# Expert value rows by a dense pass over the value table instead of row gathers

## The diff under test

The gathers of `v` and the mask are gone; `u` is still gathered. For each token `t` of a tile, VectorE makes two 128x128 matrices out of the token's 128 picks: `hot_b` has a one at the second key of each pick, `hot_a` has the pick's weight at its first key. TensorE multiplies them: the product is the token's 128x128 matrix of weights over all 16384 experts, and ScalarE copies it, four tokens at a time, into `G_rows`, which holds 256 tokens. For each 256 tokens (four passes `j`) SyncE streams the whole table `v` in 128 blocks of 128 rows through a ring of 5 slots, and TensorE multiplies each block densely, four 128x128x512 products a block, into four PSUM banks. `G_rows` takes the place of buffers that the mixer uses, so the three pieces of the mixer lie closer together, in steps 0 to 17; the building of the weight matrices has steps 19 to 22, 31 to 34, 43, 44, 49, 50, 59, 60, 65 and 66, and the passes have steps 23 to 30, 35 to 42, 51 to 58 and 67 to 74. Step 63 is the last with picks and dot products.

```diff
...
     URING = 8
-    VRING = 7
     WRING = 5
+    VRING = 5
+    ORING = 3
     BATCH = 4
-    NB = TOPK // BATCH
     AHEAD = 2
-    LEAD = 40
     NF_ALL = NT * PH
     NP = NT // 2
     N2 = 2 * P
     CHUNKS = 64
-    GROUP0 = (P + LEAD) // 4
-    LAST = 8 * NT + 13
-
-    Z_AT, G_AT, MIX0_AT, MIX1_AT = [None, 0, 14, 31], [None, 2, 16, 33], [None, 6, 21, 38], [None, 6, 23, 40]
-    READ0_AT, X1A_AT, X1B_AT = [None, 7, 22, 39], [None, 7, 24, 41], [None, 8, 25, 42]
-    TURN_AT, Q_AT = [None, 9, 26, 43], [None, 10, 27, 44]
+    PASS = NK + 4
+
+    Z_AT = [None, 0, 5, 10]
+    G_AT, MIX_AT, X1_AT, TURN_AT, Q_AT = [[None] + [z + n for z in Z_AT[1:]] for n in (1, 3, 4, 5, 6)]
+    FRONT = Q_AT[NP - 1] + 2
+    BUILD_AT = [19, 21, 31, 33, 43, 49, 59, 65]
+    V_AT = [23, 35, 51, 67]
+    END_AT = [v + 8 for v in V_AT]
+    LAST = END_AT[-1] + 2
+    S_MOVE, H2_MOVE = FRONT + 3, 3
...
+        work = sb("work", [P, NK * N2])
+        lru = work[:, 0:9 * 1288]
+        hTh = work[:, 11592:19784].rearrange("p (j k n) -> p j k n", j=NH, k=KD)
+        ybh = work[:, 19784:27976].rearrange("p (j k n) -> p j k n", j=NH, k=R)
+        yT = work[:, 27976:32072].rearrange("p (a n) -> p a n", a=G)
+        G_rows = work[:, :].rearrange("p (a t) -> p a t", a=NK)
...
+        v_slot = [wgt[:, a:a + D] for a in (0, 1024, 2560, 3584, 4608)]
+        hot_a = [wgt[:, 6144 + s * N2:6144 + s * N2 + P] for s in range(ORING)]
+        hot_b = [wgt[:, 6144 + s * N2 + P:6144 + (s + 1) * N2] for s in range(ORING)]
+        iota_keys = wgt[:, 6912:6912 + NK]
+        pick_cols = sq_junk[:, :].bitcast(f32)[:, 0:3 * P]
...
+        acc = [acc_even, acc_odd]
...
+            def load_v_row(n):
+                j, c = n // PASS, n % PASS
+                if n >= VRING:
+                    v_row_free(n - VRING)
+                if c < NK:
+                    row = t_in["v"][c * P:(c + 1) * P, :]
+                elif c == NK:
+                    row = mod_dram[0:1, 5 * D:6 * D].to_broadcast([P, D])
+                elif c < NK + 3:
+                    i = 2 * j + c - NK - 1
+                    row = x1_dram[i * P:(i + 1) * P, :]
+                else:
+                    row = t_in["final_g"].to_broadcast([P, D])
+                sp.dma_start(v_row(n), row).then_inc(v_landed[n % VRING], 16)
...
+                for j in range(NP):
+                    if V_AT[j] <= f + 1 < V_AT[j] + 8:
+                        n = PASS * j + 16 * (f + 1 - V_AT[j])
+                        for c in range(16):
+                            load_v_row(n + c)
...
-            def gather_v(n):
-                i, r = n // P, n % P
-                if r == 0:
-                    pool.wait_ge(vidx_ready, i + 1)
-                if n == 0:
-                    pool.wait_ge(merge_done, 16)
-                if n >= VRING:
-                    pool.wait_ge(v_used, n - VRING + 1)
-                at = (i % 2) * P + 32 * (r % 4) + r // 4
-                pool.indirect_dma_start(
-                    out=v_slot[n % VRING], out_offset=None, in_=t_in["v"],
-                    in_offset=bass.IndirectOffsetOnAxis(ap=vidx[:, at:at + 1], axis=0)).then_inc(v_landed[n % VRING], 16)
-
             pool.wait_ge(merge_done, KD)
-            for s in range(NT * P + P + LEAD):
-                if s < NT * P:
-                    gather_u(s)
-                if s >= P + LEAD:
-                    gather_v(s - P - LEAD)
+            for s in range(NT * P):
+                gather_u(s)
...
+            def copy_cols(i):
+                act.wait_ge(turned, i + 1)
+                nc.scalar.activation(pick_cols, bank[7][:, 0:3 * P], ACT.Copy).then_inc(cols_ready, 1)
+
+            def copy_rows(g):
+                i, at = g // 32, (g // 32 % 2) * P + 4 * (g % 32)
+                if g == 0:
+                    act.wait_ge(keys_picked, S_MOVE)
+                    for u in range(2):
+                        act.wait_ge(x1_stored[u], 16 * NP)
+                        act.wait_ge(h2_stored[u], 16 * NP)
+                if i >= 2 and g % 64 == 0:
+                    act.wait_ge(v_used, NK * (i // 2))
+                act.wait_ge(built, 4 * g + 4)
+                nc.scalar.activation(G_rows[:, :, at:at + 4], bank[6 + g % 2].rearrange("p (t a) -> p a t", t=4),
+                                     ACT.Copy).then_inc(rows_copied, 1)
...
+            def mark_picks(n):
+                i, t, s = n // P, n % P, n % ORING
+                if n == 0:
+                    dve.wait_ge(iota_loaded, 16)
+                if t == 0:
+                    dve.wait_ge(cols_ready, i + 1)
+                if n >= ORING:
+                    dve.wait_ge(built, n - ORING + 1)
+                TS(hot_b[s], iota_keys, pick_cols[:, P + t:P + t + 1], None, ALU.is_equal)
+                TS(hot_a[s], iota_keys, pick_cols[:, t:t + 1], pick_cols[:, 2 * P + t:2 * P + t + 1], ALU.is_equal, ALU.mult)\
+                    .then_inc(hot_ready, 1)
...
+                for i in range(NT):
+                    if BUILD_AT[i] <= f < BUILD_AT[i] + 2:
+                        n = P * i + 64 * (f - BUILD_AT[i]) + 16 * b
+                        for t in range(16):
+                            mark_picks(n + t)
...
             def turn(i):
                 pe.wait_ge(w_ready, PH * (i + 1))
-                if i >= 1:
-                    pe.wait_ge(vidx_ready, i)
-                    pe.wait_ge(mask_ready, i)
-                at = (i % 2) * P
-                nc.tensor.transpose(half(4, 0)[:, 0:P], eidx_f[:, at:at + P], ident)
-                nc.tensor.transpose(half(4, 0)[:, P:2 * P], w_tile[:, at:at + P], ident).then_inc(turned, 1)
-
-            def add_group(i, g):
-                n0 = P * i + 4 * g
-                if g == 0:
-                    pe.wait_ge(mask_ready, i + 1)
-                    if i == 0:
-                        pe.wait_ge(mix_read, 8)
+                if i == 0:
+                    pe.wait_ge(merge_done, 8 * NP)
+                else:
+                    pe.wait_ge(rows_copied, 32 * i)
+                for m in range(2):
+                    nc.tensor.transpose(bank[7][:, m * P:(m + 1) * P], expert_ab[:, i % 3, m, :], ident)
+                nc.tensor.transpose(bank[7][:, 2 * P:3 * P], w_tile[:, (i % 3) * P:(i % 3 + 1) * P], ident).then_inc(turned, 1)
+
+            def build(n):
+                g = n // 4
+                if n % 4 == 0 and g >= 2:
+                    pe.wait_ge(rows_copied, g - 1)
+                pe.wait_ge(hot_ready, n + 1)
+                mm(bank[6 + g % 2][:, (n % 4) * P:(n % 4 + 1) * P], hot_b[n % ORING], hot_a[n % ORING],
+                   start=True, stop=True).then_inc(built, 1)
+
+            def add_values(j, a):
+                n = PASS * j + a
+                if a == 0:
+                    pe.wait_ge(rows_copied, 64 * (j + 1))
+                    if j == 0:
+                        pe.wait_ge(score_copied, 8 * NP)
                     else:
-                        pe.wait_ge(acc_copied, i)
-                for h in range(2):
-                    for j in range(4):
-                        s = (n0 + j) % VRING
-                        if h == 0:
-                            pe.wait_ge(v_landed[s], 16 * ((n0 + j) // VRING + 1))
-                        last = mm(bank[h][32 * j:32 * j + 32, :], w_mask[:, j * 1024 + g * 32:j * 1024 + (g + 1) * 32],
-                                  v_slot[s][:, h * H:(h + 1) * H], start=(g == 0), stop=(g == 31))
-                        if h == 1:
-                            last.then_inc(v_used, 1)
+                        pe.wait_ge(sum_read, 2 * j)
+                pe.wait_ge(v_landed[n % VRING], 16 * (n // VRING + 1))
+                for t in range(2):
+                    for h in range(2):
+                        last = mm(acc[t][:, h * H:(h + 1) * H], G_rows[:, a, t * P:(t + 1) * P], v_row(n)[:, h * H:(h + 1) * H],
+                                  start=(a == 0), stop=(a == NK - 1))
+                last.then_inc(v_used, 1)
...
             for f in range(LAST):
                 for q in range(4):
-                    if q == 2 and f % PH == 1 and 1 <= f // PH <= NT:
-                        turn(f // PH - 1)
-                    n = 4 * f - GROUP0 + q
-                    if 0 <= n < NT * P // 4:
-                        add_group(n // 32, n % 32)
                     front_step(f, q)
+                    for i in range(NT):
+                        if BUILD_AT[i] <= f < BUILD_AT[i] + 2:
+                            step = 4 * (f - BUILD_AT[i]) + q
+                            if step == 0:
+                                turn(i)
+                            for t in range(16):
+                                build(P * i + 16 * step + t)
+                    for j in range(NP):
+                        if V_AT[j] <= f < V_AT[j] + 8:
+                            for a in range(4):
+                                add_values(j, 16 * (f - V_AT[j]) + 4 * q + a)
...
```

(181 more changed lines are left out.)

282 lines of the change are left out of this document (114 added, 168 removed).

## The program it belongs to

```python
def peer_block(xb, wq, keys, u_tab, v_tab):
    T = xb.shape[0]
    q = (xb @ wq).reshape(T, PEER_HEADS, 2, PEER_HALF_DIM).astype(jnp.float32)
    s = jnp.einsum('thpd,hpkd->thpk', q, keys.astype(jnp.float32))
    sv, si = lax.top_k(s, PEER_TOPK)
    cand = (sv[:, :, 0, :, None] + sv[:, :, 1, None, :]).reshape(T, PEER_HEADS, PEER_TOPK * PEER_TOPK)
    cidx = (si[:, :, 0, :, None] * N_KEYS + si[:, :, 1, None, :]).reshape(T, PEER_HEADS, PEER_TOPK * PEER_TOPK)
    top_s, pos = lax.top_k(cand, PEER_TOPK)
    eidx = jnp.take_along_axis(cidx, pos, axis=-1)
    g = jax.nn.softmax(top_s, axis=-1)
    u = jnp.take(u_tab, eidx, axis=0)
    act = jax.nn.gelu(jnp.einsum('thkd,td->thk', u, xb).astype(jnp.float32))
    v = jnp.take(v_tab, eidx, axis=0)
    return jnp.einsum('thk,thkd->td', (g * act).astype(xb.dtype), v)
```

## The kernel as it stood

| kernel before | |
|---|---|
| median of 3 executions | 3806.58 us (3806.27 to 3806.71) |
| the profiled execution | 3808.11 us, span 3806.3 us |
| TensorE busy | 2726.8 us (72%) |
| VectorE busy | 2269.5 us (60%) |
| GpSimd busy | 1983.2 us (52%) |
| ScalarE busy | 596.1 us (16%) |
| DMA | 1308.80 MB, mean 344 GB/s |
| of it, gathers (software queue) | 1073.87 MB |
| granted TensorE clock, mean | 0.852 |

### One profiled run, no edit

How to read it: one execution, slowest core, us unless ns; L and a number is a source line. 1 busy time by engine, 2 the same in 40 slices (tenths; PEclk the granted TensorE clock), 3 DMA queues, 4 the chain that set the end, 5 groups by cost and what they waited for, 6 DMA issues and landing times.

```text
span 3806.3 us, 30122 instructions
## 1 busy us (share of the span) xinstructions
PE 2726.8 (72%) x9064; PEld 1143.0 (30%) x9064; DVE 2269.5 (60%) x5243; ACT 596.1 (16%) x945; POOL 1983.2 (52%) x2072
## 2 busy tenths in 40 slices
PE   6989978786177778675777887766776566666776
PEld 2445556664133344110233443111330000001111
DVE  4445542799966666576756665677567766775000
ACT  3036650121111011000111111001110100000000
POOL 1030000344466656566666655676667677776554
PEclk8999988988588889787888888787997777777999
DMA  6342125998899999999999999999999999999998
GB/s 264 130 177 64 64 105 174 349 355 337 312 408 410 403 406 401 398 403 408 403 402 405 404 401 402 409 403 400 409 406 403 403 403 403 406 403 397 321 323 283
DMA packets 378285, 1308.80 MB, mean 344 GB/s; under 512 B 44775, under 2 KB 67431, under 8 KB 376078
## 3 DMA queue, kind: packets, MB, share of 16 engines
q0 software_dynamic: 294912, 1073.87, 72.4%
q1 hardware_dynamic: 74510, 224.66, 15.9%
q10 hardware_dynamic: 8704, 8.39, 0.6%
HBM read 1275.27 MB, written 31.49 MB: 343 GB/s over the span
## 4 chain that ended last, share of the span: by engine, by line
DMA 50%; PE 25%; DVE 10%; POOL 6%; issue 5%; ACT 2%; DVEq 1%; ACTq 0%; SPq 0%; POOLq 0%
DMA hTh<-in_v,vidx 27%; DMA ybh<-in_v,vidx 20%; PE bank L1598 10%; PE bank L1376 9%; DVE wgt L1233 5%; DMA xs<-in_u,eidx 3%; POOL xs L656 3%; POOL hTh L669 2%; PE bank L1443 2%; POOL ybh L669 1%; PE h_psum L1376 1%; PE bank L1508 1%; PE bank L1350 0%; DVEq L1236 0%; DVE cand_rep L1210 0%
## 5 line engine op out<-in xcount | busy, mean ns | idle before, releaser
L1233 DVE SCALAR_TENSOR_TENSOR wgt<-xs,h_psum 128x1024 bf16<-128x1024 f32 x1024 | 1235.0, 1220 | 748.8 <-DMA xs<-in_u,eidx 718.6
L1598 PE MATMUL bank<-hTh 128*32 128x512 f32 x2344 | 1000.7, 778 | 471.9 <-DMA hTh<-in_v,vidx 465.3
L656 POOL DMA_INDIRECT xs<-in_u,eidx x1024 | 966.1, 943 | 652.1 <-issue 243.9
L1598 PE MATMUL bank<-ybh,hTh 128*32 128x512 f32 x1752 | 797.3, 780 | 335.4 <-DMA ybh<-in_v,vidx 331.6
L669 POOL DMA_INDIRECT hTh<-in_v,vidx x586 | 554.3, 946 | 404.1 <-PE bank L1598 264.1
L669 POOL DMA_INDIRECT ybh<-in_v,vidx x438 | 415.1, 948 | 308.9 <-PE bank L1598 204.9
L1598 PEld LDWEIGHTS bank<-hTh 128*32 128x32 f32 x2344 | 143.7, 123 | 1098.5 <-DMA hTh<-in_v,vidx 918.3
L1598 PEld LDWEIGHTS bank<-ybh,hTh 128*32 128x32 f32 x1752 | 111.6, 122 | 791.4 <-DMA ybh<-in_v,vidx 664.1
L1376 PE MATMUL bank<-hTh,wgt 128*128 128x256 f32 (+1 forms) x912 | 287.7, 474 | 33.6 <-ACT lru L761 20.6
L1376 PE MATMUL bank<-lru,wgt 128*128 128x256 f32 x992 | 245.0, 401 | 20.3 <-DVE wgt L1139 18.8
L1376 PE MATMUL bank<-ybh,wgt 128*128 128x256 f32 x992 | 237.4, 397 | 4.5 <-issue 4.5
(11 more groups left out here) (239 smaller groups left out, 2573.9 us busy)
## 6 DMA issues: line engine op xcount, KB each, us to landing
wgt<-in_w_in SPq DMA_DIRECT2D x88, 512.0 KB, 6.8
wgt<-in_wq SPq DMA_DIRECT2D x52, 512.0 KB, 6.8
ybh<-in_w_mod SPq DMA_DIRECT2D x10, 2048.0 KB, 8.7
xs<-in_u,eidx POOLq DMA_INDIRECT x1024, 9.4
wgt<-in_wl SPq DMA_DIRECT2D x25, 512.0 KB, 6.9
wgt<-in_w_out SPq DMA_DIRECT2D x25, 512.0 KB, 6.7
yT<-in_w_in SPq DMA_DIRECT2D x20, 512.0 KB, 6.7
hTh<-in_v,vidx POOLq DMA_INDIRECT x586, 9.0
```

The source lines that it names most:

```text
L656: pool.indirect_dma_start(out=u_slot[s % URING], out_offset=None, in_=t_in["u"], in_offset=bass.IndirectOffsetOnAxis(ap=eidx[:, at:at + 1] ...
L1233: STT(dot_junk[k % 2], u_slot[s % URING], 1.0, h2_psum[:, :], ALU.mult, ALU.mult, accum_out=dots[:, (f % 2) * TOPK + k:(f % 2) * TOPK + k ...
L1598: last = mm(bank[h][32 * j:32 * j + 32, :], w_mask[:, j * 1024 + g * 32:j * 1024 + (g + 1) * 32], v_slot[s][:, h * H:(h + 1) * H], start=( ...
```

## Forecast, written ahead of the run

DMA was to bound front and pass steps, VectorE's comparisons to lengthen building steps. Loop start near 700 us, plus 720, 950, 1010 and 225, gave 3605 us; 330 us behind it made 3935 us, range 3800 to 4070.

## Measured

The kernel now needs 18.3% more time.

| | before | after |
|---|---|---|
| median of 4 executions | 3806.43 us (3803.82 to 3806.71) | 4503.23 us (4499.49 to 4505.34) |
| ratio | | 1.1831 (95% interval 1.1811 to 1.1852) |

The time grew by 697 us where 129 us were forecast (3935 us, range 3800 to 4070). The direction was right, and the time lies far above the range. Of the kernels under "The experiments", the one with the loads moved is a median of 4 executions, and the others are one execution each; their differences, 125 us and more, are to be held against a spread of at most 9 us between executions of one kernel.

The account below looks back on a forecast made before the run.

Parts of the forecast that it names:

- the price of one dense product: On TensorE in the passes: 91.7 / 200 = 0.458 us for each of a pass's 512 products.
- a step of a pass: Loop steps beside a pass: DMA moves 8.4 MB of `v` beside 8.4 MB of `u`, about 42 us; 24 steps, 1010 us.
- The last pass: Behind the last dot product: 512 products at 0.458 us each, 235 us.
- That the next building waits for the pass: On TensorE, between passes and buildings: its instructions run in order, so the next building waits for the pass.
- The building: VectorE's 128x128 comparisons at 280 ns each: 36 us on top of some 32 us in a step that builds.
- Fourteen building steps: Loop steps that make the weight matrices: 14 at 68 us, 950 us.
- seven bare steps: Loop steps with neither building nor pass: 7 at 32 us, 225 us.
- the front steps: 19 steps at the loop's start, with three mixer pieces: DMA-bound, some 280 MB at 390 GB/s, 720 us.
- the building and the end behind step 63: Behind the last dot product, apart from the last pass: one building, 75 us, and some 20 us for the end.
- The other side of the forecast: VectorE's 128x128 comparisons take 200 ns instead of 280: 164 us less building, 3770 us in all; chance of faster 0.14.

## Review

### Why the prediction had the direction and missed the size

**The main cause of the measured outcome.** The kernel with the change is slower because TensorE's dense products bound the four passes, 440 us each and 1760 us in all, and because the building of the weight matrices adds some 490 us that nothing hides. TensorE does passes and buildings in turn. Three of the passes run beside 24 steps of the loop and stretch them from some 1098 us (24 x 45.7) to 1320 us; the fourth runs beside nothing. In return the 1024 gathers of value rows go, which before had made a step DMA-bound at 44 us. With half of the dense products left out the kernel took 3991.8 us instead of 4503.2; with the building cut to one token in 128 it took 4013.5 us; with both it took 3514.6 us, under the 3806.4 us of the kernel before. So half of the products and the building are worth about 500 us each, they add, and together they are more than the whole loss of 697 us. What the missing gathers give back is seen in the seven steps that hold neither building nor pass: 29 us each instead of 45.7.

**The step that failed: the price of one dense product.** The prediction took 458 ns for a 128x128x512 float32 product, by dividing the busy time of a group of such products in the trace of before, 91.7 us, by its 200 records. But a float32 product stands in the trace as two records. The group belongs to the mixer's output projection, which has 128 such products in the program and 256 records in the trace of before, the 200 and these 56, so the count could have been had ahead of time:

```profile
L1508 PE MATMUL bank<-yT,lru 128*128 128x512 f32 x56 | 27.8, 641 | 9.9 <-DVE lru L1141 9.9
```

The price is nearly twice as high, and the passes show it: 1024 records for 512 products in 440 us, 0.86 us each, at a granted clock of 1.00. The Trainium skill, "FP8 and Floating Point Precision", section "TensorE Precision Notes", says that true float32 takes four passes through the array. By that rule 512 columns x 4 at 2.4 GHz, the level of a granted clock of 1.00, are an estimated 853 ns, and the trace agrees with 859.

**What followed from it, in numbers.** At 235 us a pass would have hidden under the 332 us that its gathers and value blocks need on DMA, so the prediction called a step of a pass DMA-bound at 42 us. At 440 us TensorE is the bound: 24 steps took 1320 us instead of 1010, 310 us more. The last pass, which has nothing beside it, took 440 us instead of 235, 205 us more. These two are 515 of the 568 us by which the time missed the forecast. With half of the products left out, a pass took 344 us at 400 GB/s, 43 us a step, and the last pass 223 us: that is near the 235 us which the forecast had for all of the products, so at the assumed price a step of a pass would have been DMA-bound at about the forecast 42 us.

**That the next building waits for the pass held, and it is why VectorE's waits inside a pass cost nothing.** VectorE waited 379 us in all for the scores from which it picks keys; their loads stood behind the value blocks in SyncE's queue. With those loads issued by GpSimd instead, VectorE was through its eight steps after 269 us, then waited 166 us for TensorE, and the kernel took 4501.9 us (ratio to before 1.1827 against 1.1831). The long wait moved; the end didn't.

**The building was sized about right, by two errors that nearly cancel; that is luck.** The prediction had 280 ns for each of the two comparisons of a token, 36 us on top of a step. The comparisons lasted 289 and 348 ns, longer than that, but they overlap: in the last building a token's pair started every 0.45 us, and in the building steps a row of 16 tokens took 7.6 us. A building step took 62.9 us, and 31.8 us with the building taken out, so 31 us on top. Leaving out the comparisons alone brought only 125 us: TensorE's product of each token then set a pace of 0.43 us as long as the granted clock was 0.50. Fourteen building steps took 881 us against 950 forecast, seven bare steps 203 against 225; together 91 us to the good.

**A second step failed: the front steps were not DMA-bound.** The steps 0 to 18 hold the mixer's three later pieces, and the prediction had 720 us for them with DMA as the bound, and no term for TensorE. They took 872 us with DMA at 309 GB/s. Twice in this stage TensorE is busy for 98% of some 163 us, at a granted clock of 0.98 (window and its length, busy us and records of TensorE, its weight loads, VectorE, ScalarE, GpSimd, then the granted clock, DMA share and GB/s):

```profile
944.00:1108.00 164.00, 160.62 (x754) 140.71 (x755) 70.31 (x187) 27.48 (x54) 31.47 (x34) 0.98 0.80 284
1215.00:1378.00 163.00, 160.63 (x755) 140.76 (x756) 67.40 (x176) 27.67 (x54) 31.35 (x34) 0.98 0.79 281
```

These are the steps 6, 7, 11 and 12, 327 us for four steps where the forecast had 38 us a step, 152 us. So TensorE's products of the mixer bound them; this is read from the trace, and no run took the stage apart. The stage ends 164 us later than forecast. Measured from the end of the first step to that of step 18, it is 111 us longer than before (1460.1 - 727.0 = 733 us against 1583.7 - 739.7 = 844 us). Summed: 310 + 205 + 164 - 91 - 20, the last for the building and the end behind step 63, which took 75 us where the forecast had 95, are 568 us, the whole miss.

**The other side of the forecast.** The way in which it might have turned out faster was comparisons at 200 ns. Their pace, 225 ns each (0.45 us a pair), came near that, and it didn't decide anything. The risk lay in the price of a dense product, which had been taken as known from a row.

### What to carry to other kernels

Before a price is taken from a group's busy time divided by its count, count the instructions in the program: a float32 product is two records here and 0.86 us for 512 columns at a granted clock of 1.00. A VectorE operation that overlaps the next one costs its start-to-start distance, not its duration. A change that trades DMA traffic for dense products is to be priced stage by stage on the engine that gets them: here 268 MB of stream replaced 537 MB of gathers, and it lost, as TensorE bound each pass at 440 us. A pass is hidden only as far as other work runs beside it: three passes ran beside gathers, with which DMA was the bound at 344 us once half of the products were gone, and the last, which had nothing beside it, was paid in full.

### What the runs showed of the hardware that was not expected

- Independent 128x128 float32 TENSOR_SCALARs on VectorE overlapped by 0.11 and 0.12 us in the last building: starts 0.20 and 0.25 us apart at durations of 0.31 and 0.37 us.
- A float32 product stands as two records in the trace, and its time went with its columns: 32 records of 256 columns took 6.91 us in the front steps, 0.216 us each, and a record of 512 columns took 0.43 us in the passes, each with a 128x128 weight load.
- In the passes TensorE's granted clock is 1.00 (2.4 GHz) throughout; in the building steps, where TensorE is busy for about half of the time (121.5 of 253 us), its mean is 0.63 to 0.71, between the two levels of 0.50 and 1.00 (1.2 and 2.4 GHz). With the comparisons left out, a token's product took 0.43 us at 0.50.
- DMA with gathers and a block stream together moved 400 to 406 GB/s, at shares of 1.01 to 1.03. The Trainium skill, "Perfetto Trace Analysis", section "Roofline", gives about 435 GB/s for a core's 16 DMA engines. The runs here stayed below that.
